# GpSimd instead of VectorE makes the low parts of 45 early output-weight tiles

## The diff under test

The 45 subtractions leave VectorE's lists. GpSimd does them in one run after its last attention step, in order, each when ScalarE has made the high part. VectorE then waits for all 45 before it makes the first low tile of the rest of the output projection, and that tile now stands behind slot 32 instead of among the steps of slot 31.

```diff
+            pool.wait_ge(lo_done, Q_OUT)
+            for n in range(EARLY):
+                pool.wait_ge(hi_done, Q_OUT + n + 1)
+                pool.tensor_tensor(early_los[n % EARLY_SPLITS], early_raws[n % EARLY_RAWS],
+                                   early_his[n % EARLY_SPLITS].bitcast(F32), ALU.subtract).then_inc(lo_done, 1)
...
                 def split_last(s, kq):
                     if kq < 4:
                         split_lo(s, kq)
-                    else:
-                        split_lo_early(0)
 
                 group(S_LAST_Z, steps, split_after=split_last, late=late)
-                for n in range(1, EARLY_AHEAD):
-                    split_lo_early(n)
                 for slot in range(8, SLOTS + 1):
...
                     steps(slot)
-                    for n in early_at(slot)[:1]:
-                        split_next(n + EARLY_AHEAD)
                     late(slot)
-                    for n in early_at(slot)[1:]:
-                        split_next(n + EARLY_AHEAD)
                     mixed_of(slot)
-
-            def split_next(n):
-                if n < EARLY:
-                    split_lo_early(n)
-                elif n == EARLY:
-                    split_lo_group(1, 0)
-
-            def split_lo_early(n):
-
-                dve.wait_ge(hi_done, Q_OUT + n + 1)
-                dve.tensor_tensor(early_los[n % EARLY_SPLITS], early_raws[n % EARLY_RAWS],
-                                  early_his[n % EARLY_SPLITS].bitcast(F32), ALU.subtract).then_inc(lo_done, 1)
+                dve.wait_ge(lo_done, Q_OUT + EARLY)
+                split_lo_group(1, 0)
```

## The program it belongs to

```python
h = rms_norm(x, norm_g)
proj = jnp.einsum('bsd,de->bse', h, w_in)
...
mixed = jnp.concatenate([
    out_a.astype(h.dtype) * jax.nn.silu(az),
    out_b.astype(h.dtype) * jax.nn.silu(bz),
    out_c.astype(h.dtype) * jax.nn.silu(cz)], axis=-1)
return x + jnp.einsum('bse,ed->bsd', mixed, w_out)
```

## The kernel as it stood

| what | value |
|---|---|
| median of 3 runs | 2041.82 us (2039.94 to 2045.06) |
| the profiled execution, its own time | 2044.43 us |
| its span in the trace | 2042.7 us |
| TensorE busy | 2008.2 us (98%) |
| VectorE busy | 1121.9 us (55%) |
| ScalarE busy | 891.1 us (44%) |
| GpSimd busy | 503.1 us (25%) |

### Profiler output for the unedited kernel

The page is one execution under the profiler, slowest core; times in us unless marked ns, Lnnn a source line. Parts: engine busy times, 40 slices in busy tenths (PEclk is TensorE's granted clock), DMA queues, the critical chain, the costliest instruction groups (busy, mean ns, idle before and its releaser), DMA issues.

```text
span 2042.7 us, 28729 instructions
## 1 busy us (share of the span) xinstructions
PE 2008.2 (98%) x10024; PEld 1690.6 (83%) x10024; DVE 1121.9 (55%) x1733; ACT 891.1 (44%) x1504; POOL 503.1 (25%) x400
## 2 busy tenths in 40 slices
PE   6999999999999999999999999999999999999998
PEld 5788888888888888888888888888888887788787
DVE  7611456465445555555555555555555657613797
ACT  7311343444454445445454445445444556411242
POOL 0000343251531212222221212222122210002565
PEclk9999999999999999999999999999999999999999
DMA  7322424324332222222222222323232274466646
GB/s 236 81 72 71 116 68 109 100 82 103 94 98 78 61 85 78 87 67 72 87 72 85 64 89 79 107 58 98 83 97 71 85 249 145 134 200 222 237 155 196
DMA packets 204559, 223.20 MB, mean 109 GB/s; under 512 B 17336, under 2 KB 143336, under 8 KB 203328
## 3 DMA queue, kind: packets, MB, share of 16 engines
q1 hardware_dynamic: 187760, 191.73, 31.8%
q10 hardware_dynamic: 16720, 30.45, 4.0%
HBM read 173.35 MB, written 48.78 MB: 109 GB/s over the span
## 4 chain that ended last, share of the span: by engine, by line
PE 85%; DVE 7%; ACT 2%; DMA 2%; issue 2%; POOL 1%; SPq 0%; DVEq 0%; ACTq 0%; POOLq 0%
PE acc L2266 19%; PE acc L2268 19%; PE acc L2267 19%; PE pv L2504 4%; PE turned L2489 4%; PE scores L2481 2%; PE scores L2478 2%; DVE w_lo L1724 1%; DVE act_lo L2209 1%; DMA w_raw<-in_w_in_dram 1%; PE acc L2616 1%; DVE fast_out L2222 1%; PE acc L2553 1%; PE acc L2555 1%; PE acc L2554 1%
## 5 line engine op out<-in xcount | busy, mean ns | idle before, releaser
L2266 PE MATMUL acc<-act_hi,w_hi 128*128 128x512 f32 x1848 | 737.1, 399 | 2.5 <-DVE w_lo L1724 1.9
L2268 PE MATMUL acc<-act_hi,w_lo 128*128 128x512 f32 x1848 | 722.0, 391 | 0.0
L2267 PE MATMUL acc<-act_lo,w_hi 128*128 128x512 f32 x1848 | 720.7, 390 | 0.0
L2268 PEld LDWEIGHTS acc<-act_hi,w_lo 128*128 128x128 f32 x1848 | 346.9, 188 | 75.4
L2266 PEld LDWEIGHTS acc<-act_hi,w_hi 128*128 128x128 f32 x1848 | 347.5, 188 | 69.5 <-DVE w_lo L1724 4.8
L2267 PEld LDWEIGHTS acc<-act_lo,w_hi 128*128 128x128 f32 x1848 | 347.7, 188 | 65.2
L1724 DVE TENSOR_TENSOR w_lo<-w_raw,w_hi 128x512 fp32r<-128x512 f32 x223 | 199.4, 894 | 358.6 <-ACT w_hi L1239 358.3
L1545 ACT ACTIVATE prob<-prob,neg_max 128x128 f32<-128x128 f32 (+7 forms) x160 | 124.0, 775 | 251.1 <-DVE neg_max L2035 251.1
L1159 POOL TENSOR_TENSOR vz<-raw 32x512 f32<-32x512 f32 x72 | 85.6, 1189 | 468.3 <-ACT sq L1492 465.6
L1239 ACT ACTIVATE w_hi<-w_raw 128x512 fp32r<-128x512 f32 x223 | 139.1, 624 | 137.2 <-PE acc L2268 110.1
L2051 DVE TENSOR_TENSOR pt_lo<-turned,pt_hi 128x1024 fp32r<-128x1024 f32 (+1 forms) x120 | 114.9, 957 | 146.9 <-ACT pt_hi L1553 146.3
(11 more groups left out here) (427 smaller groups left out, 3007.0 us busy)
## 6 DMA issues: line engine op xcount, KB each, us to landing
w_raw<-in_w_in_dram SPq DMA_DIRECT2D x240, 256.0 KB, 2.9
proj_scratch<-stage ACTq DMA_DIRECT2D x116, 256.0 KB, 2.1
w_raw<-in_w_out_dram SPq DMA_DIRECT2D x64, 256.0 KB, 3.5
raw<-proj_scratch SPq DMA_DIRECT2D x20, 512.0 KB, 3.4
logit_bias<-in_w_out_dram SPq DMA_DIRECT2D x35, 256.0 KB, 4.6
act_lo<-mixed_scratch SPq DMA_DIRECT2D x7, 1024.0 KB, 8.6
t_raw<-in_w_out_dram SPq DMA_DIRECT2D x28, 256.0 KB, 3.7
extra_raw<-in_w_out_dram SPq DMA_DIRECT2D x23, 256.0 KB, 3.5
```

What stands on the lines that cost most here:

```text
L2266: pe.matmul(acc, hi, xh, start=first, stop=False)
L2267: pe.matmul(acc, hi, xl, start=False, stop=False)
L2268: mm = pe.matmul(acc, lo, xh, start=False, stop=end)
```

## Expected

The prediction took TensorE to bound the kernel in this stage, as nearly everywhere. About 1.5 us saved against 3.4 us new (2 plus 1.4) made it 2 us slower: 2044 us, range 2039 to 2050.5.

## Timing with the edit

About level: a run takes 0.18% more time than it did.

After the change the kernel took 2044.84 us (median of 22 runs, 2042.67 to 2048.20) against 2041.05 us before (22 runs, 2038.60 to 2045.06): 3.8 us more, a ratio of 1.0018 with a 95% interval of 1.0013 to 1.0024. That is slower beyond the noise, and inside 0.3%. The profiled execution took 2046.31 us, its span in the trace is 2044.6 us. The profiled execution of the kernel before had taken 2044.43 us. That one lies 3.4 us above its kernel's median and this one 1.5 us above its own, so the two traces are only 1.9 us apart.

A forecast was written before the change was run, and what follows sets the result against it.

The forecast's parts named there:

- TensorE bounds the stage, and at most 5.75 us of idle time can be won: Seven windows, 1640 to 1815 us: TensorE busy 169.25 of 175 us, so at most 0.3% of the whole to win.
- 31 us leave VectorE's lists: In the changed stage, 45 subtractions of 0.69 us each were to be removed from VectorE.
- The saving: In the changed stage, softmax steps less behind low parts: 1 to 2 us less TensorE idle time, about 1.5 in total.
- 2 us of new idle time: On TensorE in the changed stage, from VectorE and GpSimd blocking each other and from low parts and loads coming later.
- Lateness: In the changed stage, each low part and the load behind it come about 0.7 us later on GpSimd.
- the crowded 25 us: From 1715 to 1740 us, VectorE busy 22.29 of 25; 14 us of GpSimd operations share with about 10 us SBUF-only work.
- The wait for the first low tile of the next stage: At the stage's end, tile ready at about 1787.1 instead of 1783.25, needed at 1785.75: 1.4 us of new TensorE wait.
- The sum: Whole kernel: about 1.5 us saved against 3.4 new, so 2 us slower, 2044 us.

## Afterwards

### Why the prediction was right in direction and range, and short in size

**The main cause.** The kernel got 3.8 us slower because GpSimd's whole-tile subtractions and VectorE's SBUF-only instructions keep each other waiting. With the 512-column subtraction replaced from the sixth tile on by seven of one column (the other columns left out), about as long in all (60 against 63 us of GpSimd's time in the stage), the kernel took 2039.61 us, 0.9998 of the kernel before (0.9989 to 1.0007); with the whole subtraction it takes 1.0018 of it (1.0013 to 1.0024). The difference is 0.20%, 4.1 us. The loss came back when GpSimd raised the counter at once, by a one-column subtraction, and then did a whole subtraction of unrelated tiles: 2045.22 us, 1.0026 (1.0016 to 1.0035). In the trace of the kernel after, VectorE's softmax scaling of 128x128 took 1.29 us instead of 0.29 inside a GpSimd instruction, and TensorE stood still for 2.27 us behind it.

**"TensorE bounds the stage, and at most 5.75 us of idle time can be won" held.** Without long GpSimd instructions a part of just that was won: with seven one-column subtractions for a tile TensorE's idle time in the seven windows from 1640 to 1815 us was 3.33 us (171.67 of 175 busy).

**"31 us leave VectorE's lists" was true of the lists and not of its time.** VectorE's busy time fell by 10.1 us. The 23 low parts of mixed activations alone, at 817 and 551 ns before and 1358 and 1138 ns after, took back 12.9 us (14 times 0.541 and 9 times 0.587).

**The saving, put at about 1.5 us because softmax steps stand less behind low parts, was mis-sized.** In the trace 1.9 us of waits went away: 1.1 for the running sums of early tiles and 0.8 for a low part of the softmax. But that was the rest of a larger saving. With seven one-column subtractions for a tile the idle time fell from 5.75 to 3.33 us, with 1.5 us of new wait at the end of the stage still in it, so freed VectorE could have won 3.9.

**The failed step is the size of "2 us of new idle time" for collisions and later loads.** Its mechanism was right for collisions: in the kernel before a VectorE subtraction that began inside a pair of GpSimd instructions had taken 1.33 us instead of 0.69 and ended 0.55 us behind the pair, and the like was seen in many places of the stage after the change. But contention is worth 4.1 us of time by the ratios, and 4.5 us of the stage where GpSimd's whole subtractions had unrelated tiles. Lateness, the other half of that step, costs 0.3 us of the stage: that much longer it was with seven one-column subtractions for a tile than with one. And I had counted collisions only for the crowded 25 us, while the windows show TensorE losing time from 1690 on (23.82 busy of 25 instead of 25.00).

**The wait for the first low tile of the next stage, put at 1.4 us because the tile now stands behind the gate product, was 1.5.** With that tile made by GpSimd straight after the other 45 the wait was gone and the kernel took 2043.82 us, 1.0013 of the kernel before (1.0004 to 1.0022). What this saves of the total is not clear of the noise.

**The sum**, 1.5 saved against 3.4 new, gave 2 us, and the trace has 2.0 us more idle time. That agreement is luck in its two large terms. By one trace of each kernel the saving was 3.9 us where 1.5 was forecast (what lateness costs is already taken off), and the new idle time from collisions was 4.4 (7.75 us idle after the change against 3.33 with seven one-column subtractions) where 2 was forecast for collisions and lateness together. Both were 2.4 us too small, and the two errors cancel.

The measured time grew by 3.8 us (2.7 to 4.9 by the interval). The median of 2044.84 us lies 0.8 us over the forecast 2044. A part of that nearness is the other reference: the forecast added 2 us to a median of 2041.82 from 3 runs, and the median of 22 is 2041.05. Why 2.0 us of idle time became 3.8 us of total is open. The two profiled executions are themselves only 1.9 us apart (2046.31 against 2044.43 us), as the profile of the kernel before is of an execution 3.4 us above its median and the other of one 1.5 us above; so the remaining 1.9 us cannot be looked for in these two traces. The mean granted clock of the runs may hold some of it: it was 0.99918 over 22 runs of the kernel after, and 0.99936 and 0.99948 over 28 and 21 runs of the kernel before, by my estimate 0.4 to 0.6 us of 2041.

The rule behind the collisions is also in the Trainium skill, page "SBUF — State Buffer", section "Who interferes with whom". A VectorE instruction with two SBUF inputs contends with a GpSimd instruction that reads SBUF, and one with at most one SBUF input outside the two-port modes does not. In a two-port mode, which `tensor_scalar` can enter, whichever engine issues first has the shared pair of ports for its whole instruction and the other is blocked. The trace agrees in all three kinds: two SBUF inputs slowed (817 to 1358 ns), `tensor_scalar` slowed (289 to 1287 ns), one SBUF and one PSUM input unchanged (1223 and 1218 ns).

### What to carry to other kernels

Before work moves from VectorE to GpSimd, count VectorE's remaining instructions in that stretch that work from SBUF alone, and charge each that may begin inside a GpSimd instruction with the rest of it; a small step in front of TensorE (here a scaling of 0.29 us) suffers most in proportion. Instructions with one source in PSUM kept their length here (1223 and 1218 ns). And when a helper engine takes over a run of work, look at where the first item of the next run lands in the old engine's list.

### What the runs showed of the hardware

- A one-column GpSimd subtraction took about 190 ns in the median where seven stood in a row, a 512-column one with nothing in its way 1.27 to 1.31 us. Many short instructions held VectorE up far less than one long one of about the same total: with seven of one column for each weight tile VectorE was busy 57.27 us of 114, with one whole subtraction 70.62 us.
- Waiting goes both ways: GpSimd's subtraction took 1.30 us alone and 1.44 us on average in the kernel after, up to 2.10 us at 1737.06.
- A wait of 2.27 us on TensorE was followed by matmuls of twice the usual length (0.78 us, granted clock 0.93 in that window) in one profiled execution, and a wait of 2.3 us by none (1.00) in the kernel whose GpSimd also made the first low tile of the next stage. What a single trace says of the clock is not the change's until other runs show it too.
